# Compression of the samples' blocks: three products on block differences and a summed weight, in place of four

### What is the reference?

```python
def compress(rows, cmp_w1, cmp_b1, cmp_w2, knorm_g):
    L = rows.shape[0]
    M = L // CMP_STRIDE
    sub = rows[:M * CMP_STRIDE].reshape(M, CMP_STRIDE, 2, B_KV_HEADS, B_HEAD_DIM)
    first = jnp.einsum('mpchd,cpde->mche', sub, cmp_w1[:, :CMP_STRIDE])
    second = jnp.einsum('mpchd,cpde->mche', sub, cmp_w1[:, CMP_STRIDE:])
    hid = jax.nn.silu(first[:-1] + second[1:] + cmp_b1[None, :, None, :])
    out = jnp.einsum('mche,ced->mchd', hid, cmp_w2)
    end = jnp.arange(M - 1, dtype=jnp.int32) * CMP_STRIDE + (CMP_LEN - 1)
    return rope(rmsnorm(out[:, 0], knorm_g), end), out[:, 1]
```

### Which lines change?

For a pair of neighbouring blocks, even E_m and odd O_m, the hidden layer before the bias is formed as W1 E_m + W2 O_m = W1 (E_m - O_m) + (W1 + W2) O_m, and W1 O_m + W2 E_{m+1} = W2 (E_{m+1} - O_m) + (W1 + W2) O_m. So `xt` is laid out with even and odd blocks apart, VectorE forms both differences, and TensorE forms three sets of 8 products (256, 256 and 252 columns) in place of 16 products of 508 columns. VectorE adds the shared product to the other two and writes `hid`; ScalarE's SiLU then works in SBUF. ScalarE does all 16 copies out of the transposes' banks per sample, and GpSimd copies all 8 pieces. The summed weight and one of the differences are kept in the space of `S.sz`, which is stored to DRAM in the prompt's phase and loaded back in the sample phase after the last hidden layer.

```diff
--- before.py
+++ after.py
@@ -1529,7 +1529,104 @@
     dve.drain().then_inc(E["kc_done"], 1)
 
 
-COMPRESS_SEMS = "xt_tr xt_a xt_d hid_mm hid_ok out_mm kc_sum kc_root kc_done"
+def pairs_pe(pe, E, it, M, piece, xt, step, hid, w1, w_sum, w2, bank, ident, between):
+
+
+    H = M // 2
+    for c in range(2):
+        for j in range(8):
+            h, half = j // 2, j % 2
+            f = c * 8 + j
+            if f >= 3:
+                pe.wait_ge(E["xt_a"], it * 16 + f - 2)
+            src = piece(c, h)
+            for q in range(4):
+                k = half * 4 + q
+                last = pe.transpose(bank[:, f % 3, q * M:(q + 1) * M], src[:, k * P:(k + 1) * P], ident[0:M, 0:M])
+            last.then_inc(E["xt_tr"], 1)
+        between(c)
+        pe.wait_ge(E["xt_d"], it * 8 + 4 * c + 4)
+        if c == 1:
+            pe.wait_ge(E["pre_ok"], it * 2 + 1)
+        even, odd, both = bank[:, 3, 0:BKV * H], bank[:, 3, BKV * H:BKV * (M - 1)], bank[:, 4, 0:BKV * H]
+        for k in range(8):
+            pe.matmul(both, w_sum[:, c, k, :], xt[:, k, 1, :, :], start=(k == 0), stop=(k == 7))
+        for k in range(8):
+            pe.matmul(even, w1[:, c, k, :], xt[:, k, 0, :, :], start=(k == 0), stop=(k == 7))
+        for k in range(8):
+            last = pe.matmul(odd.rearrange("p (h m) -> p h m", h=BKV), w1[:, c, 8 + k, :], step[:, k, :, 0:H - 1], start=(k == 0),
+                             stop=(k == 7))
+        last.then_inc(E["hid_mm"], 1)
+    between(2)
+    pe.wait_ge(E["hid_ok"], it * 2 + 2)
+    for c in range(2):
+        for h in range(BKV):
+            at = (c * BKV + h) * BD
+            last = pe.matmul(bank[0:M - 1, 4, at:at + BD], hid[:, c, h, :], w2[:, c, :], start=True, stop=True)
+    last.then_inc(E["out_mm"], 1)
+
+
+def pairs_act(act, E, it, M, xt, hid, b1, ss, bank, eps, between):
+
+    def silu(c):
+        act.wait_ge(E["pre_ok"], it * 2 + c + 1)
+        act.activation(hid[:, c, :, :], hid[:, c, :, :], ACT.Silu, bias=b1[:, c:c + 1]).then_inc(E["hid_ok"], 1)
+
+    for c in range(2):
+        for j in range(8):
+            f, half = c * 8 + j, j % 2
+            act.wait_ge(E["xt_tr"], it * 16 + f + 1)
+            if c == 1 and j == 0:
+                act.wait_ge(E["hid_mm"], it * 2 + 1)
+            act.copy(xt[:, 4 * half:4 * half + 4, :, j // 2, :],
+                     bank[:, f % 3, 0:4 * M].rearrange("p (k m o) -> p k o m", k=4, o=2)).then_inc(E["xt_a"], 1)
+        if c == 0:
+            between(0)
+    silu(0)
+    act.wait_ge(E["hid_mm"], it * 2 + 2)
+    between(1)
+    silu(1)
+    between(2)
+    act.wait_ge(E["kc_sum"], it + 1)
+    act.activation(ss[0:M - 1, 0:BKV], ss[0:M - 1, 0:BKV], ACT.Sqrt, scale=1.0 / BD, bias=eps[0:M - 1, 0:1]).then_inc(
+        E["kc_root"], 1)
+
+
+def pairs_dve(dve, E, it, M, xt, step, hid, kcv, ss, tmp, g, C, bank, between):
+    H = M // 2
+
+    def pre(c):
+        dve.wait_ge(E["hid_mm"], it * 2 + c + 1)
+        both = bank[:, 4, 0:BKV * H].rearrange("p (h m) -> p h m", h=BKV)
+        dve.tensor_copy(tmp[:, 0:BKV * H].rearrange("p (h m) -> p h m", h=BKV), both)
+        dve.drain()
+        both = tmp[:, 0:BKV * H].rearrange("p (h m) -> p h m", h=BKV)
+        dve.tensor_tensor(hid[:, c, :, 0:M - 1:2], bank[:, 3, 0:BKV * H].rearrange("p (h m) -> p h m", h=BKV), both, ALU.add)
+        dve.tensor_tensor(hid[:, c, :, 1:M - 1:2], bank[:, 3, BKV * H:BKV * (M - 1)].rearrange("p (h m) -> p h m", h=BKV),
+                          both[:, :, 0:H - 1], ALU.add).then_inc(E["pre_ok"], 1)
+
+    for c in range(2):
+        for h in range(BKV):
+            dve.wait_ge(E["xt_a"], it * 16 + c * 8 + 2 * h + 2)
+            even, odd = xt[:, :, 0, h, :], xt[:, :, 1, h, :]
+            dve.tensor_tensor(step[:, :, h, 0:H - 1], even[:, :, 1:H], odd[:, :, 0:H - 1], ALU.subtract)
+            dve.drain()
+            dve.tensor_tensor(even, even, odd, ALU.subtract).then_inc(E["xt_d"], 1)
+        if c == 0:
+            between(0)
+        pre(c)
+    between(1)
+    between(2)
+    dve.wait_ge(E["out_mm"], it + 1)
+    dve.tensor_copy(kcv[0:M - 1, :], bank[0:M - 1, 4, :])
+    dve.drain()
+    x = kcv[0:M - 1, 0:BKV * BD].rearrange("p (a h d) -> p a h d", a=1, h=BKV)
+    norm_rope(dve, x, BKV, tmp, ss, g[0:M - 1, :], C("cos_c")[0:M - 1].unsqueeze(1), C("sin_c")[0:M - 1].unsqueeze(1),
+              E["kc_sum"], E["kc_root"], it + 1)
+    dve.drain().then_inc(E["kc_done"], 1)
+
+
+COMPRESS_SEMS = "xt_tr xt_a xt_d hid_mm pre_ok hid_ok out_mm kc_sum kc_root kc_done"
 
 
 def load_blocks(pool, I, S, name, out, loaded):
@@ -1564,7 +1661,7 @@
         nm = sb("nm", [P, 3, 2]); den = sb("den", [P, 3, 2]); coef = sb("coef", [P, 3, 2])
         bank = ps("bank", [P, 8, 512])
         names = (COMPRESS_SEMS + """ rows_in page_in w_in kct_tr kct_ok vcr_in vcr_zero sc_mm max_ok exp_ok p_ok tr pt_a pt_d
-            pv_mm o_ok b1_in b1_tr c_arg c_exp c_ok coef_ok spill""").split()
+            pv_mm o_ok b1_in b1_tr c_arg c_exp c_ok coef_ok spill sz_out""").split()
         E = {n: sem(n) for n in names}
         C = S.C
 
@@ -1598,6 +1695,7 @@
             sp.dma_start(S.kg0[:, :], I["kv_knorm_g"][0].partition_broadcast(P)).then_inc(E["w_in"], 16)
 
             sp.dma_start(S.x_scratch, S.x1[:, :, :]).then_inc(E["spill"], 16)
+            sp.dma_start(S.sz_scratch, S.sz[:, :, :]).then_inc(E["sz_out"], 16)
 
             pages = I["page_table"].rearrange("n j -> j n").unsqueeze(1)
             for m in range(PAGE // CST):
@@ -1609,6 +1707,7 @@
                 sp.dma_start(vcr[32 * i:32 * i + M - 1, :], kcv[0:M - 1, BKV * BD:]).then_inc(E["vcr_in"], 16)
             sp.wait_ge(E["rows_in"], 16)
             sp.wait_ge(E["spill"], 16)
+            sp.wait_ge(E["sz_out"], 16)
             sp.wait_ge(E["vcr_in"], 16 * G)
 
         @block.gpsimd
@@ -1875,7 +1974,10 @@
         pieces = sb("pieces", [P, 3, CST * BD])
         sel = sb("sel", [P, NPG, KV2])
         winr = sb("winr", [P, TT, KV2])
-        xt = S.spare[:, 0:8 * BKV * M].rearrange("p (k h m) -> p k h m", k=8, h=BKV)
+        xt = S.spare[:, 0:8 * BKV * M].rearrange("p (k o h m) -> p k o h m", k=8, o=2, h=BKV)
+        sz = flat(S.sz[:, :, :], "pkt")
+        w_sum = sz[:, 0:16 * P].rearrange("p (c k e) -> p c k e", c=2, k=8)
+        step = sz[:, 16 * P:16 * P + 16 * M].rearrange("p (k h m) -> p k h m", k=8, h=BKV)
         ktw = sb("ktw", [P, 2, 512])
         hid = sb("hid", [P, 2, BKV, M - 1])
         NK = [PAST + SS, WIN + SS]
@@ -1913,7 +2015,7 @@
         qz = sb("qz", [P, 2, R])
         ss = sb("ss", [P, 8])
         bank = ps("bank", [P, 8, 512])
-        names = (COMPRESS_SEMS + """ next_in rows_in sel_in win_in rows_used piece_d v_used zero_ok qz_ok kct_tr kct_ok cs_mm
+        names = (COMPRESS_SEMS + """ next_in sz_in rows_in sel_in win_in rows_used v_used zero_ok qz_ok kct_tr kct_ok cs_mm
             cs_max cs_exp cs_ok pct_tr pct_ok imp_mm imp_ok group_mm hide_ok k_tr k_a k_d sc_mm sc_ok new_mm max_ok exp_ok
             p_tr p_ok pd_ok oc_mm oc_ok pv_mm o2_ok o_tr ot_ok pass_pe pass_pool piece_ok pieces_used""").split()
         E = {n: sem(n) for n in names}
@@ -1923,7 +2025,7 @@
         W_AT, WN_AT, SN_AT = 2 * SS, 2 * SS + NT[1] * R, 2 * SS + (NT[1] + 1) * R
 
         chunks = [("win", 0)] + [("sel", c) for c in range(4)]
-        xf = flat(xt[:, :, :, :], "pkhm")
+        xf = flat(xt[:, :, :, :, :], "pkohm")
 
         def key_bank(f):
 
@@ -1947,7 +2049,6 @@
 
 
             sp.wait_ge(E["rows_used"], NS)
-            sp.wait_ge(E["piece_d"], NS * 2)
             w = I["b_w_out"][0].rearrange("(a h g d) n -> h a d g n", a=2, h=2, g=G)
             wring = S.stage[:, :].rearrange("p (c k n) -> p c k n", c=2, k=KD)
             for c in range(2):
@@ -1955,7 +2056,10 @@
                     for a in range(2):
                         sp.dma_start(wring[h * BD:(h + 1) * BD, c, a * G:(a + 1) * G, :], w[h, a, :, :, c * 512:(c + 1) * 512]).then_inc(
                             E["next_in"], 16)
+            sp.wait_ge(E["hid_mm"], NS * 2)
+            sp.dma_start(S.sz[:, :, :], S.sz_scratch).then_inc(E["sz_in"], 16)
             sp.wait_ge(E["next_in"], 16 * 8)
+            sp.wait_ge(E["sz_in"], 16)
 
         @block.gpsimd
         def _(pool):
@@ -1976,8 +2080,6 @@
 
                         hold(pool, E["v_used"], n + 1, E["pass_pool"])
                         load_blocks(pool, I, S, "cache_kv_sel", flat(sel[:, :, :], "pac"), E["sel_in"])
-                    if f % BKV == BKV - 1:
-                        continue
                     if f >= 3:
 
                         hold(pool, E["xt_tr"], n * 16 + 2 * (f - 2), E["pass_pool"])
@@ -1989,7 +2091,6 @@
                 if next_rows:
                     pool.tensor_copy(S.blk[:, :], S.blocks[:, bass.ds(n + 1, 1)])
                     pool.drain()
-                    hold(pool, E["piece_d"], n * 2 + 2, E["pass_pool"])
                     load_blocks(pool, I, S, "cache_kv_cmp", S.stage[:, :], E["rows_in"])
 
```

(21 more changed lines are left out.)

### What does the profiler show before the change?

How to read it: one execution, slowest core, us unless ns; L and a number is a source line. 1 busy time by engine, 2 the same in 40 slices (tenths; PEclk the granted TensorE clock), 3 DMA queues, 4 the chain that set the end, 5 groups by cost and what they waited for, 6 DMA issues and landing times. The chain is left out here.

```text
span 2424.0 us, 25222 instructions
## 1 busy us (share of the span) xinstructions
PE 2188.5 (90%) x9169; PEld 1246.0 (51%) x9169; DVE 742.4 (31%) x1535; ACT 476.2 (20%) x1055; POOL 215.0 (9%) x329
## 2 busy tenths in 40 slices
PE   6998999999999999889899986878888898888978
PEld 3226646554664654368443674545544454445447
DVE  2013223322322232301212405565243323333242
ACT  1111201201120220100200123444222212222120
POOL 0000010010010001000000001333201010101000
PEclk9998999999999999989999987888999999999989
DMA  6752361353145136242113551000322333213420
GB/s 185 268 219 81 132 234 54 119 185 111 70 177 205 42 120 239 89 151 69 35 69 70 165 162 65 1 1 1 157 87 97 128 156 121 116 75 156 133 59 37
DMA packets 118889, 281.15 MB, mean 116 GB/s; under 512 B 33112, under 2 KB 41758, under 8 KB 115335
## 3 DMA queue, kind: packets, MB, share of 16 engines
q1 hardware_dynamic: 100636, 170.50, 21.0%
q0 software_dynamic: 12928, 109.54, 11.3%
q10 hardware_dynamic: 5268, 0.36, 0.2%
HBM read 227.72 MB, written 60.86 MB: 119 GB/s over the span
## 5 line engine op out<-in xcount | busy, mean ns | idle before, releaser
L1472 PE MATMUL sample_bank<-area 128*128 128x508 f32 x512 | 221.8, 591 | 0.0
L1285 PE MATMUL proj_bank<-stage,area 128*128 128x512 f32 (+1 forms) x400 | 175.7, 600 | 6.3 <-ACT area L1347 6.3
L1472 PEld LDWEIGHTS sample_bank<-area 128*128 128x128 f32 x512 | 96.0, 190 | 116.2 <-issue 116.2
L1010 DVE SCALAR_TENSOR_TENSOR mlstm_cring<-mlstm_cring,mlstm_cur_old,mlstm_bank 128x512 f32<-128x512 f32 x128 | 87.1, 743 | 216.0 <-PE mlstm_bank L781 216.0
L764 PE MATMUL mlstm_bank<-stage,h 128*128 128x512 f32 (+1 forms) x320 | 142.4, 598 | 0.0
L1250 PE MATMUL proj_bank<-area,stage 128*128 128x272 f32 x512 | 119.4, 397 | 20.4 <-DMA area<-act_scratch 20.4
L707 PE MATMUL mlstm_bank<-h,stage 128*128 128x272 f32 x512 | 120.6, 398 | 7.6 <-SPq L592 7.6
L1285 PEld LDWEIGHTS proj_bank<-stage,area 128*128 128x128 f32 (+1 forms) x400 | 69.7, 176 | 111.8 <-issue 110.3
L756 PE MATMUL mlstm_bank<-h,stage 128*128 128x272 f32 x512 | 121.2, 395 | 0.0
L1250 PEld LDWEIGHTS proj_bank<-area,stage 128*128 128x128 f32 x512 | 98.4, 192 | 41.0 <-issue 20.5
L315 PE MATMUL start_bank<-stage,start_c_t 128*9 128x512 f32 x256 | 113.0, 600 | 2.1 <-DMA stage<-in_kv_ada_w 0.6
(11 more groups left out here) (463 smaller groups left out, 2818.3 us busy)
## 6 DMA issues: line engine op xcount, KB each, us to landing
stage<-in_a_w_in SPq DMA_DIRECT2D x16, 2048.0 KB, 8.0
mlstm_cring<-in_state_C SPq DMA_DIRECT2D x32, 1024.0 KB, 5.6
o_Cs<-mlstm_cring POOLq DMA_DIRECT2D x32, 1024.0 KB, 4.7
stage<-in_a_ada_w SPq DMA_DIRECT2D x6, 2048.0 KB, 8.2
stage<-in_b_ada_w SPq DMA_DIRECT2D x6, 2048.0 KB, 8.2
stage<-in_kv_ada_w SPq DMA_DIRECT2D x4, 2048.0 KB, 8.0
stage<-in_a_w_out SPq DMA_DIRECT2D x4, 2048.0 KB, 8.2
sample_winr<-in_cache_kv_win SPq DMA_DIRECT2D x8, 1024.0 KB, 5.5
```

The source lines that it names most:

```text
L1010: dve.scalar_tensor_tensor(c, c, cur_old[:, n:n + 1], bank[:, b_big("outer", n * KH + k), :], ALU.mult, ALU.add).then_inc(E["c_new"], 1)
L1285: last = pe.matmul(o[0:rows, :], h[:, k, at:at + rows], w[:, k, :], start=(k == 0), stop=(k == KD - 1))
L1472: last = pe.matmul(bank[:, 3, 0:n].rearrange("p (h m) -> p h m", h=BKV), w1[:, c, s * 8 + k, :], xt[:, k, :, s:s + M - 1], start=(k == 0 a ...
```

### How long did it take before?

| what | value |
|---|---|
| time, median of 3 runs | 2423.54 us (2422.31 to 2426.21) |
| the profiled execution's own time | 2425.67 us |
| span of its trace | 2424.0 us, 25222 instructions |
| granted TensorE clock, mean | 0.946 |
| TensorE products busy | 2188.5 us (90%) |
| TensorE weight loads busy (beside the products) | 1246.0 us (51%) |
| VectorE busy | 742.4 us (31%) |
| ScalarE busy | 476.2 us (20%) |
| GpSimd busy | 215.0 us (9%) |
| DMA | 281.15 MB, mean 116 GB/s |

### What happened to the run time?

Slower: a run takes 1.7% more time than it did.

The change made the kernel slower: 2465.08 us (median of 6 runs, 2463.5 to 2466.34) against 2423.93 us for the kernel before, a ratio of 1.0167 with a 95% interval of 1.0154 to 1.018. That is 41 us more; the forecast was 25 us less.

What follows compares the result with a forecast made beforehand. TensorE, busiest and in order, was taken to bound the sample loop; per sample -6.5 (products) + 2.9 (waits) + 0.55 (additions) = -3.1 us, eight times -25 us, giving 2399 us, range 2387 to 2413.

Steps and rivals of the forecast that it cites:

- The products: TensorE's compression products in the sample loop: 13.9 us a round become 10.6 us, saving 52 us over 16 rounds.
- The price for narrow products: TensorE records of widths 252 and 256: an estimated 220 ns each, at 0.87 ns a column, weight load hidden.
- The wait for the subtractions: Before each round's products: TensorE waits some 1.4 us, twice a sample, for VectorE, done about 7.7 us after round start.
- The price of one subtraction: VectorE, two per head in each round: some 0.68 us each, taken from 0.43 us for 256 columns.
- a TensorE that is ready at 6.3 us: In each round, TensorE can start products after 5.3 us of transposes and 1.04 us of key transposes.
- its way to the slower side: GpSimd and VectorE slow each other in SBUF: each round waits 4 us, time near 2441 us; chance of slower 0.06.
- The additions behind the values' products: Before the activation, a copy and two additions of about 0.42 us delay the output products by 0.55 us a sample.
- ScalarE and GpSimd as sole copiers: During transposes: ScalarE's 585 ns copies just hold the 0.66 us pace; GpSimd's 1.04 us per piece fits too.
- The sum of the weights: Summing the weights costs VectorE about 2 us once, half hidden.
- The store and the reload of 2.2 MB: The extra transfers of 2.2 MB lie beside compute, with little other transfer going on.

### Why was the prediction wrong?

The kernel became 41 us slower (2465.1 against 2423.9 us), where 25 us less was forecast, because the products now stand behind VectorE's subtractions. Two steps of the forecast failed. It priced the products behind that wait as if TensorE's clock stayed at its higher level, which left out 30 us, and it put the wait at 1.4 us a round (a round is one sample's keys or values, 16 in all), which was 31 us too little in sum. TensorE idles for 57.1 us in front of the first of the three sets, and this idling also lowers its granted clock, so that the first set takes 349 ns a record where the other two take 226 and 223. With one wait moved, so that the set that needs no subtraction goes first, the same kernel took 2388.1 us, 77 us less than the changed kernel and 1.4% under the kernel before: the arithmetic of the change is good, its order was not.

Point by point:

- **The products (forecast 10.6 us a round in place of 13.9, 52 us saved).** The price for narrow products was right, its condition was not. With the subtractions left out, the rounds' products took 10.3 and 10.6 us, 53.5 us less than before. But the forecast took the pace of a stream at full clock for products that start behind a wait it had itself found. In the changed kernel they took 12.5 and 12.3 us (keys and values) at a mean granted clock of 0.81 to 0.86. With the idle waits filled by products that nobody reads, the waits stayed and the products fell to 10.4 and 10.6 us, at 1.00; the kernel took 2434.4 us, 31 us less. This missing term is the largest error. The Trainium skill, "TensorE: Matmul & The Clock Gate", section "HAM oscillation — how this bites in real kernels", tells of this pattern with a wait for DMA: TensorE stands idle between bursts of products, and every burst starts at the lower rate. The trace agrees for a wait on VectorE, with 349 against 226 ns a record.
- **The wait for the subtractions (forecast 1.4 us a round, 22 us in all).** The mechanism was named rightly, and for the values' round even its end: forecast 7.7 us behind the first transpose, measured 7.76. That close a hit is partly luck: four heads were put at 1.5 us each and took 1.36 us where nothing disturbed them, and a slower first subtraction (0.96 us beside a GpSimd copy) made up for half of the difference. The price of one subtraction, 0.68 us, was met, though the 0.43 us for 256 columns from which it was taken would give 0.85 us in proportion. Two sizes were off. The forecast compared both rounds with a TensorE that is ready at 6.3 us, a mean over rows with waits in them. Before the change that holds for the keys (6.4 us), but the values' products started at 5.1 us; there the loss is 2.65 us, not 1.4, which is 10 us more over 8 samples. And in the keys' round the subtractions end at 10.2 us (12.1 in the first sample, where the first subtraction took 3.06 us beside GpSimd's copies), so that the mean loss is 4.0 us, not 1.4, which is 21 us more over 8 samples.
- **Why the keys' subtractions end late.** In that round four copies of GpSimd follow one another, and three subtractions beside them took 1.24, 1.37 and 1.51 us against 0.68 us without them. With GpSimd copying a quarter of each piece, the keys' products started 2.4 us earlier, 19 us over 8 samples, and the kernel took 2434.4 us: so nearly all of the 21 us by which the keys' wait was forecast too short goes with GpSimd's copies. The forecast had this as its way to the slower side, with waits of 4 us a round and 2441 us; the idle time measured is 3.6 us a round, part of it from this, and the time is higher since the clock was left out there as well. The Trainium skill, "SBUF — State Buffer", section "Who interferes with whom", says that a VectorE instruction with two SBUF inputs contends with a GpSimd instruction that reads SBUF. The subtractions are of that form, and the trace agrees: 58.6 us for one of the two kinds, 44.8 us with the quarter copies.
- **The additions behind the values' products (forecast +0.55 us a sample).** Measured +0.36 us, 3 us in all; their place was right.
- **ScalarE and GpSimd as sole copiers.** Both kept the pace: ScalarE's 8 copies of a round took 4.0 us. The sum of the weights took VectorE 2.29 us (forecast 2 us) and ended 4.0 us before the sample phase's first transpose. The store and the reload of 2.2 MB cost nothing that shows: the sample phase starts 1.5 us earlier than before.
- **Not settled:** the rest of each sample, scores and softmax, is 0.9 us longer (7 us in all). It stayed at 36.7 to 37.0 us, against 36.05, also where the waits were moved, filled or gone, so the wait is not its cause. It comes in two lengths: 36.2 us at a mean granted clock of 0.91 and 37.5 us at 0.86, in turn, where the kernel before had 35.8 us at 0.90 in all samples but the first (37.6 us at 0.86). So a part goes with a lower clock, and some 0.4 us is there even at 0.91; what causes either was not tried.

The sum over the terms (us): forecast -25; the clock in the products +30; the keys' wait +21; the values' base +10; the rest of the sample +7; smaller terms -2. That gives +41.

### What carries over to other kernels?

Before an engine's saving is counted, look at which result its first instruction will wait for; if new work of another engine lies ahead of it, issue first the part that does not need it (here one moved wait turned +41 us into -36 us). Price products behind a new wait at the lower granted clock for a part of their length unless a trace shows otherwise (here 12.1 to 12.8 us a round in place of 10.4 to 10.6). And take the base of a wait from each round's own timeline: a mean over two rounds hid that the values' products had started 1.3 us sooner than the keys' (5.1 against 6.4 us behind the first transpose), and so lost more to the same wait.

### What did the runs show of the hardware?

- Keeping TensorE busy with 51 us of products that nobody reads made the changed kernel 31 us faster: they lie in time that was idle, and the products behind them run at a granted clock of 1.00 in place of 0.81 to 0.86.
- A shorter wait need not save the clock. Where GpSimd copied only a quarter of each piece, TensorE in a keys' round idled 1.2 us, transposed for 1.1 us and idled 1.8 us, and the products behind still ran at a mean of 0.78, lower than behind the longer wait (0.81 to 0.86): the clock had fallen 1.1 us before they began.
- GpSimd copies of a quarter of the data do not cost a quarter: 128x256 took 516 ns on average, 128x1024 took 1143 ns in the changed kernel and 1040 ns where VectorE's subtractions were left out.
- Transposes with little idle time in and behind them did not lower the clock. In the kernel before, TensorE spent 6.44 us on transposes (5.05 us busy) ahead of the keys' products, and these ran at 1.00 (in the first sample the clock rose within the transposes, at a mean of 0.74, and the products ran at 1.00); in the changed kernel the same 5.05 us of transposes, followed by 4.0 us of idle time, had products at 0.81 to 0.86 behind them.
